# First expert tile in four steps of 512 features, logits split by token half, and a search among eight experts

## What was changed

The last two blocks of features are turned and multiplied in halves of the tokens. Tokens 256 to 511 (`("hb", c, 1)`) are turned inside the last wide product and copied by ScalarE, tokens 0 to 255 after it. The search for the top two runs on the eight logits of the chosen group, gathered by a mask and a sum, in place of all 32. The first tile takes quarters of 512 features: select, scale, gate, up, four times. The four loads that follow the tile's own (the gate weights of the four experts of the second tile) are issued as halves. One matrix product that only kept TensorE busy before `select` is gone, and VectorE's scaling of the first two quarters stands at other places of its program.

```
+                g[6] = [("ph", 0, 3), ("ht", 6, 0), ("ht", 6, 1), ("hb", 0, 1), ("hb", 1, 1), ("ph", 3, 6), ("lg", 6),
+                        ("pr", p, 6), ("rT",), ("lr", 1), ("hb", 0, 0), ("hb", 1, 0), ("lr", 0), ("fin", p)]
-        gaps.append([("ht", 7, 0), ("ht", 7, 1), ("lr",)])
...
-            for j in range(FOUR_L):
-                if j < 4:
-                    four.append(expert(2 + j))
+            for j in range(4):
+                four.append(expert(2 + j))
+                first_half(four[j], parts[j], 0, 0, 3 + j // 2, j % 2)
+            for j in range(4):
+                second_half(four[j], parts[j], 0, 0)
+            for j in range(4, FOUR_L):
                 part(four[j % 4], parts[j], j // 8, j // 4 % 2)
...
-            keep_warm(TURN_BANK[0], 1)
...
+            def first_tile(parts, owner):
+                for f in range(4):
+                    select((f,))
+                    if f == 1:
+                        do(("id",))
+                    pe.wait_ge(xT_free, f + 1)
+                    for which in range(2):
+                        step = 2 * (f // 2) + which
+                        here = parts[2 * step:2 * step + 2]
+                        if f == 2:
+                            slot, before = here[0]
+                            pe.wait_ge(slot_in[slot], 16 * (before + 1))
+                            pe.wait_ge(half_in[which], 16)
+                        else:
+                            for slot, before in here:
+                                pe.wait_ge(slot_in[slot], 16 * (before + 1))
+                        for c in range(4 * f, 4 * f + 4):
+                            for g in range(4):
+                                slot = here[owner[g]][0]
+                                last = mm(B(2 + which, [(1, FE)], 32 * g, 32), F(XT0 + c * CAP + 32 * g, 32),
+                                          F(SLOT[slot] + (c % 8) * FE, FE), start=(c == 0), stop=(c == KD - 1))
+                                if c % 8 == 7 and last_of_owner(owner, g):
+                                    last.then_inc(slot_used[slot], 1)
+                        if f % 2 == 0:
+                            last.then_inc(half_read, 1)
...
-            settle(ts(F(ROG, 16), F(ROG, 16), 1.0, BIG, SU, M))
-            tt(V(REL, [(NE, TB), (EPG, NGRP), (1, EPG)]), el, V(ROG, [(4, TB), (1, NGRP), (0, EPG)]), AD).then_inc(free[bank], 1)
+            tt(V(REL, all4), el, chosen, M).then_inc(free[bank], 1)
-            ex = V(REL, [(NE, TB), (1, NE)])
-            first_max(ex, NE, RV1, RO1, RTMP, RCM)
-            settle(v.scalar_tensor_tensor(F(REL, 128), F(RO1, 128), -BIG, F(REL, 128), M, AD))
-            first_max(ex, NE, RV2, RO2, RTMP, RCM)
+            settle(v.tensor_reduce(F(RX, TB * EPG), V(REL, [(NE, TB), (1, EPG), (EPG, NGRP)]), AX.X, AD))
+            first_max(V(RX, eight), EPG, RV1, RO1, RTMP, RCM)
+            settle(v.scalar_tensor_tensor(F(RX, TB * EPG), F(RO1, TB * EPG), -BIG, F(RX, TB * EPG), M, AD))
+            first_max(V(RX, eight), EPG, RV2, RO2, RTMP, RCM)
-            settle(tt(F(AS, 128), F(RO1, 128), F(RO2, 128), AD))
+            settle(tt(F(RX, TB * EPG), F(RO1, TB * EPG), F(RO2, TB * EPG), AD))
+            settle(tt(V(AS, all4), V(RX, [(EPG, TB), (0, NGRP), (1, EPG)]), chosen, M))
...
-            turned(0, (0,), XT0)
+            settle(tt(V(REL, all4), V(REL, all4), chosen, M))
-            turned(0, (1,), XT0)
+            turned(0, (0,), XT0)
...
             settle(v.tensor_copy(F(EID, NOV + 1).bitcast(I32), F(REI, NOV + 1)))
+            turned(0, (1,), XT0)
             s = ("id",)
```

More of the change, by code:

```diff
@@ L280, in build @@
         at[0] = E0 + 6144
-        RGM, RGD, RGE, ROG, RTMP, RCM, REL = (take(n) for n in (4, 5 * TB, 5 * TB, 16, 128, 4, 128))
+        RGM, RGD, RGE, ROG, RTMP, RCM, REL, RX = (take(n) for n in (4, 5 * TB, 5 * TB, 16, 128, 4, 128, TB * EPG))
         RV1, RV2, RO1, RO2, AS, RGS = (take(n) for n in (4, 4, 128, 128, 128, 4))
@@ L452, in build @@
             if p == WO_P[-1]:
-                g[6] = [("ph", 0, 3), ("ht", 6, 0), ("ht", 6, 1), ("ph", 3, 6), ("lg", 6), ("pr", p, 6), ("rT",), ("fin", p)]
+                g[6] = [("ph", 0, 3), ("ht", 6, 0), ("ht", 6, 1), ("hb", 0, 1), ("hb", 1, 1), ("ph", 3, 6), ("lg", 6),
+                        ("pr", p, 6), ("rT",), ("lr", 1), ("hb", 0, 0), ("hb", 1, 0), ("lr", 0), ("fin", p)]
             gaps += g
-        gaps.append([("ht", 7, 0), ("ht", 7, 1), ("lr",)])
         steps = [("xT", t, q) for t in range(TB) for q in range(4)] + [s for gap in gaps for s in gap]
@@ L483, in build @@
         BANKED = ("xT", "ab", "cT", "rb", "w1T", "kk", "st", "y5", "hs", "hk", "hu", "ho", "hz", "al", "aw", "az",
-                  "ht", "rT", "rc", "ro", "rr", "rk", "id")
+                  "ht", "hb", "rT", "rc", "ro", "rr", "rk", "id")
         small, spare, ticking = [0, 1, 2, 3, 4, 5, 6, 7], [], False
@@ L1381, in do @@
                         last = tr(B(bank, [(1, P)], off=t * P), F(H0 + t * D + (2 * i + c) * P, P), ident)
+                elif kind == "hb":
+                    c, half = s[1:]
+                    for n in (4, 5) if half else (6,):
+                        once_copied(("pr", WO_P[-1], n))
+                    for i in range(2):
+                        t = 2 * half + i
+                        last = tr(B(bank, [(1, P)], off=i * P), F(H0 + t * D + (14 + c) * P, P), ident)
                 elif kind == "rT":
@@ L1388, in do @@
                 elif kind == "lr":
+                    half = s[1]
                     for c in range(2):
-                        once_copied(("ht", 7, c))
-                        for t in range(TB):
+                        once_copied(("hb", c, half))
+                        for t in (2 * half, 2 * half + 1):
                             last = mm(B(bank, [(1, 36)], off=t * 36), F(HTB + (2 + c) * S + t * P, P),
-                                      F(WR + (14 + c) * 64, 36), start=False, stop=(c == 1), skip_group_check=True)
+                                      F(WR + (14 + c) * 64, 36), start=False, stop=(c == 1 and half == 0), skip_group_check=True)
+                    if half:
+                        return
                 elif kind == "rc":
@@ L1447, in select @@
                     last.then_inc(xT_full, 1)
[L1449 to L1454, removed]
             def combine(m, t):
@@ L1487, in hidden_back, with first_products @@
                 last.then_inc(hT_full, 1)
-            def first_products(n, parts, owner, later, ahead=None, xt=XT):
+            def first_products(n, parts, owner, split):
                 ne = max(owner) + 1
-                if xt == XT:
-                    pe.wait_ge(xT_free, 4 * n + 4)
-                for step, (which, half) in enumerate((FIRST_ORDER if xt != XT else ORDER)[:4]):
+                pe.wait_ge(xT_free, 4 * n + 4)
+                if split:
+                    for s in half_in:
+                        pe.wait_ge(s, 16 * 4)
+                for step, (which, half) in enumerate(ORDER[:4]):
                     bank = 2 + which
                     here = parts[step * ne:(step + 1) * ne]
[L1497 to L1500, removed]
+                    for slot, before in here:
+                        pe.wait_ge(slot_in[slot], 16 * (before + 1))
                     for c in range(8 * half, 8 * half + 8):
[L1502 to L1506, removed]
                         for g in range(4):
                             slot = here[owner[g]][0]
-                            last = mm(B(bank, [(1, FE)], 32 * g, 32), F(xt + c * CAP + 32 * g, 32),
+                            last = mm(B(bank, [(1, FE)], 32 * g, 32), F(XT + c * CAP + 32 * g, 32),
                                       F(SLOT[slot] + (c % 8) * FE, FE), start=(c == 0), stop=(c == KD - 1))
@@ L1512, in first_products @@
                                 last.then_inc(slot_used[slot], 1)
[L1513 to L1516, removed]
+                    yield step
+            def first_tile(parts, owner):
[12 more added lines that the diff above has]
+                        else:
+                            for slot, before in here:
+                                pe.wait_ge(slot_in[slot], 16 * (before + 1))
+                        for c in range(4 * f, 4 * f + 4):
[7 more added lines that the diff above has]
+                            last.then_inc(half_read, 1)
             def down_block(slot, m, q):
@@ L1521, in down_block, with expert_tile @@
                 return F(at_ + m * 512, 512) if q < 2 else V(at_ + m * 256, [(1024, 2), (1, 256)])
-            def expert_tile(n, par, pair, parts, owner, first=False):
+            def expert_tile(n, par, pair, parts, owner, first=False, split=False):
                 ne = max(owner) + 1
                 if first:
-                    select((0, 1))
-                    first_products(n, parts, owner, False, during_first, XT0)
-                else:
-                    first_products(n, parts, owner, True)
```

(43 more changed lines are left out.)

## The program it belongs to

```
h  = h + einsum('bse,ed->bsd', mix, w_out)
hn = rms_norm(h, ffn_norm_g)
gl = hn @ w_group                       # 512 x 4
el = (hn @ w_router).reshape(512, 4, 8)
g_idx  = argmax(gl); el_sel = el[t, g_idx]        # the 8 of the group
top_vals, top_idx = top_k(el_sel, 2)
gates = softmax(top_vals) * softmax(gl)[g_idx]
h_e = silu(xs @ w_gate[e]) * (xs @ w_up[e])       # 2048 -> 512
y   = h_e @ w_down[e]                             # 512 -> 2048
out = rms_norm(h + scatter_add(y * gate))
```

## Where the time went without the edit

| what | value |
|---|---|
| time, median of 3 runs (lowest, highest) | 1898.34 us (1895.19, 1899.38) |
| the profiled execution's own time | 1895.62 us |
| its span | 1893.8 us |
| TensorE busy | 1773.5 us, 94% |
| VectorE busy | 750.8 us, 40% |
| mean granted TensorE clock | 0.974 of full speed |
| DMA share in each 100 us from 985 to 1785 us | 1.01, at 425 to 427 GB/s |
| DMA share, all queues, whole span | mean 267 GB/s, 505.74 MB |

### One profiled run, no edit

The page is one execution under the profiler, slowest core; times in us unless marked ns, Lnnn a source line. Parts: engine busy times, 40 slices in busy tenths (PEclk is TensorE's granted clock), DMA queues, the critical chain, the costliest instruction groups (busy, mean ns, idle before and its releaser), DMA issues.

```text
span 1893.8 us, 30543 instructions
## 1 busy us (share of the span) xinstructions
PE 1773.5 (94%) x12903; PEld 1088.4 (57%) x12903; DVE 750.8 (40%) x1422; ACT 242.7 (13%) x581; POOL 181.0 (10%) x207
## 2 busy tenths in 40 slices
PE   6999999999999989999987599999999999999985
PEld 4888899878997878888532133332333333333321
DVE  7666685366457543332511112231222322232311
ACT  4012211200325330000100000000000000000021
POOL 1453342000000000000010000000000000000001
PEclk9999999999999999999998799999999999999988
DMA  6343333322112155221989999999999999999997
GB/s 224 104 140 91 101 91 93 100 91 64 60 63 78 51 211 198 73 88 47 374 371 427 426 426 425 425 426 425 426 425 426 426 426 425 426 426 426 419 415 320
DMA packets 67464, 505.74 MB, mean 267 GB/s; under 512 B 18712, under 2 KB 18988, under 8 KB 37688
## 3 DMA queue, kind: packets, MB, share of 16 engines
q1 hardware_dynamic: 47666, 475.85, 62.0%
q0 software_dynamic: 5728, 19.56, 3.0%
q10 hardware_dynamic: 13936, 8.36, 1.8%
HBM read 496.92 MB, written 14.04 MB: 270 GB/s over the span
## 4 chain that ended last, share of the span: by engine, by line
PE 72%; DMA 20%; DVE 3%; ACT 1%; issue 1%; SPq 1%; POOLq 0%; DVEq 0%; ACTq 0%
PE psum L1509 18%; PE psum L1151 16%; DMA arena<-in_moe_w_gate 14%; PE psum L1148 10%; PE psum L1117 10%; PE psum L1465 6%; PE psum L1550 4%; DMA arena<-in_moe_w_up 3%; DMA arena<-in_moe_w_down 2%; PE psum L1217 1%; DVE arena L1978 1%; PE psum L1445 1%; SPq L873 1%; PE psum L1357 1%; DVE arena L1981 1%
## 5 line engine op out<-in xcount | busy, mean ns | idle before, releaser
L1509 PE MATMUL psum<-arena 128*32 128x512 f32 x3584 | 417.7, 620 | 50.5 <-DMA arena<-in_moe_w_gate 21.3
L1978 DVE TENSOR_TENSOR arena<-psum,arena 128x512 f32<-128x512 f32 (+3 forms) x299 | 197.9, 677 | 390.9 <-PE psum L1465 355.5
L1151 PE MATMUL psum<-arena 128*128 128x256 f32 x1456 | 323.2, 381 | 1.2 <-DVE arena L1978 1.2
L1509 PEld LDWEIGHTS psum<-arena 128*32 128x32 f32 x3584 | 119.6, 114 | 340.0 <-issue 335.3
L1151 PEld LDWEIGHTS psum<-arena 128*128 128x128 f32 x1456 | 273.8, 190 | 39.1 <-issue 2.1
L1978 DVE TENSOR_TENSOR arena<-arena,psum 128x256 f32<-128x256 f32 (+1 forms) x143 | 70.4, 492 | 410.3 <-PE psum L1117 124.1
L1148 PE MATMUL psum<-arena 128*128 128x128 f32 x1792 | 205.1, 276 | 0.0
L1148 PEld LDWEIGHTS psum<-arena 128*128 128x128 f32 x1792 | 202.2, 192 | 1.3 <-issue 0.8
L1550 PE MATMUL psum<-arena 128*32 128x512 f32 x1664 | 185.8, 605 | 16.8 <-DMA arena<-in_moe_w_down 16.8
L1117 PE MATMUL psum<-arena 128*128 128x256 f32 x896 | 198.3, 381 | 0.5 <-issue 0.5
L1465 PE MATMUL psum<-arena 128*128 128x512 f32 x416 | 193.6, 609 | 2.3 <-issue 2.3
(11 more groups left out here) (249 smaller groups left out, 1079.4 us busy)
## 6 DMA issues: line engine op xcount, KB each, us to landing
arena<-in_moe_w_gate SPq DMA_DIRECT2D x63, 2048.0 KB, 26.0
arena<-in_moe_w_up SPq DMA_DIRECT2D x63, 2048.0 KB, 24.7
arena<-in_moe_w_down SPq DMA_DIRECT2D x54, 2048.0 KB, 26.5
arena<-in_w_in SPq DMA_DIRECT2D x86, 512.0 KB, 4.6
arena<-in_w_out SPq DMA_DIRECT2D x16, 1024.0 KB, 5.7
arena<-in_moe_w_down SPq DMA_DIRECT2D x12, 1024.0 KB, 15.5
arena<-in_x SPq DMA_DIRECT2D x8, 1024.0 KB, 12.7
arena<-in_moe_w_down SPq DMA_DIRECT2D x16, 512.0 KB, 12.1
```

Source lines behind the costliest of these rows:

```text
L1151: last = mm(B(bank, [(1, HB)]), F(w + i * P, P), F(a, HB), start=start, stop=(i == KH - 1), skip_group_check=True)
L1509: last = mm(B(bank, [(1, FE)], 32 * g, 32), F(xt + c * CAP + 32 * g, 32), F(SLOT[slot] + (c % 8) * FE, FE), start=(c == 0), stop=(c == KD ...
L1978: return v.tensor_tensor(o, a, b, op)
```

## Timing with the edit

About level: a run takes 0.17% more time than it did.

The changed kernel takes 1900.57 us in the median (1898.6 to 1901.85) against 1897.01 us (1895.03 to 1900.65) for the kernel before in the same comparison: a ratio of 1.0017, 95% interval 1.001 to 1.0024, so about 3.2 us slower. The two profiled executions (1901.79 and 1895.62 us) lie 6.2 us apart, further than the medians, so a loss read from the profiles is larger than the typical one.

What follows compares the result with a forecast made beforehand. The prediction took the DMA stream of expert weights, full from about 985 us, as the bound. Holes of about 9.5 us afterwards against 8.4, less 0.6, gave 0.5 us slower: 1898.8 us, between 1894.5 and 1902.5.

Steps and rivals of the forecast that it cites:

- The stream of expert weights sets the end, and only its holes count: DMA engines, full from about 985 us: only bytes, unchanged, and time the stream stands still before then change the kernel's end.
- The hole of 956 to 963 us closes, because half slots are reloaded near 956 us, after the third quarter's gate product: Second hole beside the first expert tile, 115 GB/s and about 5.1 us lost: earlier half-slot reloads should close it.
- The second halves leave near 945 us: Loads into second halves of the first tile's slots: issue moves from 938.98 us to near 945 us.
- the sum as it was written: Selection, gate and up quarters, next selection, places' product, another gate quarter; start 1 us earlier, about 1 us waiting: near 945.
- The first hole shrinks to about 1.5 us: Hole of 932 to 937 us, about 3.3 us lost: first halves leaving near 932 us cut it to about 1.5 us.
- A new hole of about 8 us: DMA stream from 939 us: first halves last 5 us and second halves come late, opening about 8 us.
- Shorter search and logits start the loads 0.8 us earlier, worth 0.6 us: Before the expert loads: search on 8 instead of 32 columns and shorter logits, loads about 0.8 us earlier, perhaps 0.6 us gained.
- The other side: the new hole is filled and about 4 us gained: Row gather fills the new hole, delayed halves keep the queue fed: about 4 us gained, 1894 us; faster given 0.17.

Runs made afterwards that it cites:

- the routing alone: Kernel before with only the logits split by token half and the search among eight, first tile and loads unchanged: 1897.44 us, ratio 1.0000.
- the first tile alone: Kernel before with only the first tile's four steps and the halved loads, logits and search unchanged: 1899.75 us, ratio 1.0015.

## Looking back

### Why the prediction had the right side and too small a size

The prediction said 0.5 us slower, 1898.8 us; the time is 1900.57 us, about 3.2 us slower than before by the ratio. That is inside the stated range, 1894.5 to 1902.5 us, but the cost was put at a sixth of what it is. The main cause is the one that it named: the four steps of the first tile free the second halves of the weight slots later, SyncE waits for that in program order with loads behind it that could already go, and the DMA engines stand still. Between 943 and 952 us they move 22 GB/s where the kernel before moved 419. With the four steps and their loads alone put into the kernel before, the time rose by 2.8 us (ratio 1.0015); with the routing alone no change was seen (1.0000, with 1.7 us of noise either way). With only SyncE's order mended, first halves ahead of second halves, the changed kernel was back at the time of before (0.9997).

- **"The stream of expert weights sets the end, and only its holes count."** Right. From 985 to 1785 us the traffic is 426 GB/s in both kernels. In the profiles of six kernels the traffic lost between 898 and 1000 us and the time go together: 13.2 to 13.4 us lost at 1896.8 to 1897.4 us, 15.8 to 18.4 us lost at 1899.3 to 1900.6 us. The kernel with SyncE's order mended ends the tile's gate and up products 4.9 us later than the kernel before (973.85 against 968.97 us) and is no slower, so TensorE's later end is not what costs.
- **"The hole of 956 to 963 us closes, because half slots are reloaded near 956 us, after the third quarter's gate product."** The window did fill (430 GB/s, 115 before), but not by that step: the reload left at 961.95 us, 0.3 us before the issue that ended the hole in the kernel before (962.29 us). Six halves of 1 MB that the new hole had held back, issued from 950.30 us on, were still being moved. The hole was shifted to an earlier place more than closed: with the halves sent in the better order, 957 to 964 us fell back to 316 GB/s.
- **"The second halves leave near 945 us."** Mis-sized: 950.30 us. The start was put 1 us earlier than before and came 1.65 us later (loads at 923.33 instead of 921.68 us). The first selection ran in part at the lower clock and took 5.41 us, where half of the old one, 3.9 us, had been put. And 1 us had been put for waits for VectorE's scaling; instead TensorE waited 1.41 us for the partner's gate weights and 1.36 us for its up weights. These were issued at 923.33 and 923.79 us, and the first up product now follows a quarter of the gate product, where it used to follow a whole half. The three terms are 2.7, 1.5 and 1.8 us, together the 6 us between the sum as it was written, 944.3 us, and 950.30 us.
- **"The first hole shrinks to about 1.5 us."** Mis-sized: 933 to 939 us moves 216 GB/s, a loss of 3.0 us, against 3.7 us before (161 GB/s). The first halves were to leave near 932 us and left at 936.21 us, 0.65 us later than before (935.56 us), for the late start, the slow selection and the wait for the gate weights.
- **"A new hole of about 8 us."** Right in size (8.5 us). But the sum put the holes at 9.5 us afterwards against 8.4 before, and the profiled executions show, from 933 to 975 us, 13.4 against 9.9. Missing were half of the first hole and one of 1.3 us at 972 to 975 us: two of the halved loads wait on a shared semaphore until an earlier half has landed (8.4 us of waits on SyncE). That wait could be read in `first_half` and was passed over.
- **"Shorter search and logits start the loads 0.8 us earlier, worth 0.6 us."** Wrong in this execution. The steps did shrink, from 0.30 to 0.19 us each, and the search took 4.9 instead of 5.6 us. But the logits, split by token half, did not come earlier (search from 912.47 instead of 911.97 us), and the products that only keep TensorE busy before the count took 6.04 us, mostly at a clock of 0.50, instead of 3.70 us at 1.00; the count waited for them. With the routing alone there was no gain either (1897.44 against 1896.96 us, within the noise). With one such product instead of four the loads left about 1.1 us earlier, counted from the loads ahead of the routing, and the median fell by about 1 us, which the intervals do not separate.
- **"The other side: the new hole is filled and about 4 us gained."** The hole was not filled; the gather of token rows, which was to help, starts at 949.22 us, at its end.

What stays open is the split of the small rest: 2.8 us for the first tile alone and 3.2 us for the whole leave 0.4 us, less than the intervals resolve. The shared semaphore's wait was not taken away by itself, and neither was the later start of the loads.

The Trainium skill (DMA: Bandwidth & Descriptors, section on the anatomy of one DMA, SWDGE path) states that DMA engines do not wait on semaphores; the wait is on the sequencer that issues. By that rule a wait for one slot also holds loads for slots already free. The trace agrees: the two first halves of the down weights left only at 951.27 us, behind SyncE's wait of 13.1 us for the gate weights' slot, and from 938.22 us when put ahead of it (in a profile that is 1.8 us earlier already ahead of the routing).

### What to carry to other kernels

Where one engine issues the loads, check for each new step which load its slot release frees and what stands behind that load in the program; splitting a tile into interleaved steps closes one hole in the stream and can open a larger one earlier. In a kernel that ends with a full stream, compare the bytes moved up to a fixed moment: here they told a change of 2 to 3 us in 1900 us, where TensorE's busy share read 94% and 93%. Before moments of two profiles are compared, check how far apart they are ahead of the changed code. A step that shortens a chain does not help as long as work put there to fill the wait ends last.

### What the runs showed of the hardware that was not expected

TensorE's clock fell to its lower level (0.50, 1.2 of 2.4 GHz) at 911 to 913 us in the changed kernel and in all four experiments, for some 3 to 14 us, but in the profiled execution of the kernel before only at 922 us. What preceded the fall was short products of 36 columns and a wait of 1.5 to 1.7 us for VectorE. The kernel with the first tile alone gives TensorE the same work up to there as the kernel before, with the same wait of 1.71 us, and fell at 911 us all the same: in these two executions the same work met different clocks. There is one profile of each kernel, so whether this changes from execution to execution of one kernel was not seen. The Trainium skill (TensorE: Matmul & The Clock Gate, Part 1) says of the start of a kernel that the number of products at the lower clock varies from run to run. No run here shows that for the start; in mid-kernel the two traces differ in the same way. With the lower clock for all or part of them, the eight rows of busy-keeping products took 5.40 to 6.70 us instead of 3.70 us.
